# A two-layer hybrid decoder trunk: the second row block's input projection bank by bank, and its attention norms reordered

## What was changed

TensorE's list for the second row block now makes bank 0 of its input projection for all eight chunks first, then the second-level products of row block 0 (keys and values first, then queries), and only then bank 1. The second-level products of row block 1 come partly before and partly between the transposes of row block 0, where they had stood after the first scores. The single transpose of the window keys goes last, into another bank, and has its own wait. VectorE scales and rotates in smaller steps in a new order, rotates the shared rotary key once and scales it per head afterwards; ScalarE's and GpSimd's lists follow. The output norm of each row block is taken in two halves with a reciprocal root each, through the banks of `UV[0]`, and the second row block's first half is transposed before the last output chunks of row block 0.

```diff
@@ TensorE: the input projection by banks
-            def input_main(l, t, chunks):
+            def input_main(l, t, chunks, banks=range(2)):
...
-                    freed = k == 0 if t == 0 else k % 2 == 0 and k > 0
-                    for n in range(2):
+                    freed = k == 0 if t == 0 else k % 2 == 0 and k > 0 and 1 in banks
+                    for n in banks:
...
-                if chunks[-1] == KD - 1:
-                    last.then_inc(main_done, 1)
+                        if k == KD - 1:
+                            last.then_inc(main_done if n else latent_main, 1)
@@ TensorE: the order of the mixing part
                 input_tail(l, 0)
-                input_main(l, 1, range(0, 2))
+                input_main(l, 1, range(0, 4), [0])
                 transpose_latent(l, 0)
-                input_main(l, 1, range(2, 4))
-                latent_products(l, 0)
-                input_main(l, 1, range(4, KD))
+                input_main(l, 1, range(4, KD), [0])
+                kv_products(l, 0)
+                q_products(l, 0)
+                input_main(l, 1, range(0, 5), [1])
+                transpose_latent(l, 1)
+                input_main(l, 1, range(5, KD), [1])
                 input_tail(l, 1)
-                transpose_qk(l, 0, 0, 5)
-                transpose_latent(l, 1)
-
-                pe.wait_ge(qk_act, l * (2 * TB) + 2)
+                kv_products(l, 1)
+                transpose_qk(l, 0, range(4))
+                q_products(l, 1)
+                transpose_qk(l, 0, [4])
+
                 pe.wait_ge(qk_dve, l * TB + 1)
-                scores(l, 0, 0)
+                scores(l, 0, 0).then_inc(unit_freed, 2)
                 scores(l, 0, 1)
-                latent_products(l, 1)
+                pe.wait_ge(qk_act, l * (3 * TB) + 3)
                 transpose_probs(l, 0, 0)
-                scores(l, 0, 2).then_inc(unit_freed, 2)
+                scores(l, 0, 2)
...
                 values(l, 0, 2)
-                transpose_qk(l, 1, 0, 3)
+                transpose_qk(l, 1, range(0, 3))
                 transpose_probs(l, 0, 3)
-                transpose_qk(l, 1, 3, 5)
+                transpose_qk(l, 1, [3])
                 values(l, 0, 3)
...
-                for k in range(4, KD - 1):
+                transpose_norm(l, 2, 1, range(4))
+                for k in range(4, KD):
                     output_chunk(l, 0, k)
-                transpose_norm(l, 2, 1)
-                output_chunk(l, 0, KD - 1)
-                for k in range(KD):
+                for k in range(4):
                     output_chunk(l, 1, k)
-                    if k == 3:
+                transpose_norm(l, 2, 1, range(4, KD))
+                for k in range(4, KD):
+                    output_chunk(l, 1, k)
+                    if k == 4:
                         transpose_norm(l, 3, 0)
@@ VectorE: the order of the mixing part
                 latent_norm(l, 0)
                 window_sums(l, 0)
                 latent_lo(l, 0)
-                window_norm(l, 0)
+                window_scale(l, 0)
+                window_rotate(l, 0)
+                latent_norm(l, 1)
                 mla_sums(l, 0)
-                mla_norm(l, 0)
-                latent_norm(l, 1)
+                kpe_rotate(l, 0)
+                latent_lo(l, 1)
+                mla_nope(l, 0)
+                mla_rope(l, 0)
+                window_sums(l, 1)
                 qk_copies(l, 0)
-                window_sums(l, 1)
-                latent_lo(l, 1)
+                window_scale(l, 1)
+                kpe_rotate(l, 1)
+                mla_sums(l, 1)
                 maxima(l, 0, 0)
                 maxima(l, 0, 1)
-                window_norm(l, 1)
+                mla_nope(l, 1)
                 maxima(l, 0, 2)
-                mla_sums(l, 1)
+                mla_rope(l, 1)
                 latent_result(l, 0)
                 maxima(l, 0, 3)
-                mla_norm(l, 1)
+                window_rotate(l, 1)
                 qk_copies(l, 1)
@@ VectorE: new parts
+            def kpe_rotate(l, t):
+                dve.wait_ge(tail_copied, l * TB + (t + 1))
+                dve.tensor_tensor(kpe_g, kpe[:, t, :], sgain[:, SG_MK:SG_MK + ROPE], ALU.mult)
+                dve.drain()
+                dve.tensor_tensor(kpe_r, kpe_g, cs[:, t, 0, :], ALU.mult)
+                swapped(heads(kpe_t, 1), heads(kpe_g, 1), 1, t)
+                dve.drain()
+                dve.tensor_tensor(kpe_r, kpe_r, kpe_t, ALU.add)
...
+            def mla_rope(l, t):
+                q = heads(q_rope, MH)
+                tmp = heads(rot_tmp[:, 0:256], MH)
+                dve.drain()
                 dve.tensor_tensor(q, q, spread(rs_m[:, t, 0:4], ROPE), ALU.mult)
+                dve.tensor_tensor(heads(k_rope, MH), over_heads(kpe_r, MH), spread(rs_m[:, t, 4:8], ROPE), ALU.mult)
...
@@ ScalarE: the order of the mixing part
-                latent_and_window(l, 0)
+                latent_squares(l, 0)
+                swa_copies(l, 0)
+                tail_copies(l, 0)
                 latent_high(l, 0)
-                mla_parts(l, 0)
+                latent_squares(l, 1)
+                kv_squares(l, 0)
+                q_squares(l, 0)
+                latent_high(l, 1)
...
@@ GpSimd: a reciprocal root for each half of the output norm
                 if k == 2:
-                    pool.wait_ge(ss_ready, n + 2)
-                    rstd(rs_x[:, t, :], ss_x[:, t, :], consts[:, 1, 0:2], rstd_ready)
+                    for seg in range(2):
+                        pool.wait_ge(ss_ready, n + seg + 1)
+                        rstd(rs_x[:, t, seg:seg + 1], ss_x[:, t, seg:seg + 1], consts[:, 1, 0:1], out_rstd)
                     return
```

More of the change, by code:

```diff
@@ L140, in hybrid_trunk @@
         attn = sb("attn", [P, D])
-        kpe_g = attn[:, D - ROPE:D]
         kpe = heads(attn[:, 512:512 + TB * ROPE], TB)
+        kpe_sq = heads(attn[:, 640:640 + TB * ROPE], TB)
+        kpe_g, kpe_t, kpe_r = (attn[:, D - j * ROPE:D - (j - 1) * ROPE] for j in (3, 2, 1))
         xg = xn
@@ L183, in hybrid_trunk @@
         maxi = sb("maxi", [P, 2, 4])
+        mix_gain = sb("mix_gain", [P, DEPTH, KD])
         UV = [pb(f"UV{t}", [P, 2, 512]) for t in range(TB)]
@@ L202, in hybrid_trunk @@
         rstd_ready = sem("rstd_ready")
+        out_rstd = sem("out_rstd")
         xn_ready = sem("xn_ready")
@@ L224, in hybrid_trunk @@
         sum_ready = sem("sum_ready")
+        latent_main = sem("latent_main")
         main_done = sem("main_done")
@@ L233, in hybrid_trunk @@
         swa_copied = sem("swa_copied")
+        tail_copied = sem("tail_copied")
         swa_ss = sem("swa_ss")
@@ L236, in hybrid_trunk @@
         swa_used = sem("swa_used")
+        swa_ready = sem("swa_ready")
+        kv_done = sem("kv_done")
         mla_done = sem("mla_done")
@@ L257, in norm_no, with rstd_no, out_no @@
             return (l * NORMS + k) * TB + t
+        def rstd_no(l, k, t):
+            return (l * 3 + {0: 0, 1: 1, 3: 2}[k]) * TB + t + 1
+        def out_no(l, t, seg):
+            return (l * TB + t) * 2 + seg + 1
         def xn_no(l, k, t):
@@ L412, in _ @@
                 norm_rstd(l, 1, 1)
[L413 to L416, removed]
+                latent(l, 0)
+                window(l, 0)
+                latent(l, 1)
+                mla(l, 0)
+                window(l, 1)
+                mla(l, 1)
                 for k in (2, 3):
@@ L449, in norm_squares @@
                     act.wait_ge(x_ready, x_for(l, k, t, b))
-                    junk = squares[:, t * D + b * 512:t * D + (b + 1) * 512] if k == 1 else UV[t][:, b, :]
+                    junk = UV[t][:, b, :] if k == 0 else squares[:, t * D + b * 512:t * D + (b + 1) * 512]
                     act.activation(junk, x[:, t, b * 512:(b + 1) * 512], ACT.Square,
@@ L455, in norm_hi @@
                 for b in banks:
-                    src = UV[t][:, b, :]
+                    src = UV[0 if k == 2 else t][:, b, :]
                     if k == 1:
@@ L554, in ffn, with latent_squares @@
                 last_group(l, f)
-            def latent_and_window(l, t):
-                act.wait_ge(main_done, l * TB + (t + 1))
+            def latent_squares(l, t):
+                act.wait_ge(latent_main, l * TB + (t + 1))
                 if t == 0:
@@ L573, in latent_and_window, with swa_copies @@
                                ).then_inc(latent_ss, 1)
+            def swa_copies(l, t):
+                act.wait_ge(main_done, l * TB + (t + 1))
+                flat = work[:].rearrange("p a b -> p (a b)")
                 act.activation(swa_raw[:, 0:512], A[t][:, 1, :], ACT.Copy)
@@ L584, in latent_high @@
             def latent_high(l, t):
                 act.wait_ge(latent_psum, l * TB + (t + 1))
-                act.activation(act_hi[:, t, 0:3, :], UV[t][:, 1, 0:384], ACT.Copy).then_inc(latent_hi_done, 1)
-            def mla_parts(l, t):
-                act.wait_ge(mla_done, l * TB + (t + 1))
```

(144 more changed lines are left out.)

27 lines of the change are left out of this document (10 added, 17 removed).

## The program it belongs to

```python
for l in range(DEPTH):                       # DEPTH = 2, SEQ = 256, D_MODEL = 1024
    x = x + 0.5 * swiglu(rmsnorm(x, ffn1_norm[l]), ...)          # D_FF = 2816
    h = rmsnorm(x, mix_norm[l])
    c_q, c_kv, k_pe, q_s, k_s, v_s = jnp.split(h @ w_in[l], split_idx, axis=-1)  # 256|128|64|512|128|128
    q_a = rmsnorm(c_q, ...)  @ mla_w_q_b[l]      # 4 heads of 128 + 64 (rotary)
    kv_a = rmsnorm(c_kv, ...) @ mla_w_kv_b[l]    # 4 heads of 128 key + 128 value
    k_a = concat([k_nope, broadcast(k_pe)])
    q_a, k_a = rmsnorm per head of 192, then rotary on the last 64
    out_a = dense_causal_attention(q_a, k_a, v_a, mla_scale)
    q_b, k_b = rmsnorm per head of 64, then rotary           # 8 query heads, 2 key heads
    out_b = sliding_window_sink_attention(q_b, k_b, v_b, swa_sinks[l], swa_scale)
    mixed = concat([rmsnorm(out_a, ...), rmsnorm(out_b, ...)])
    x = x + mixed @ w_o[l]
    x = x + 0.5 * swiglu(rmsnorm(x, ffn2_norm[l]), ...)
return x
```

## Where the time went without the edit

| | before |
|---|---|
| median of three runs | 977.63 us |
| profiled execution's own time | 982.73 us |
| its span | 980.8 us |
| TensorE matmul busy | 956.0 us (97%) |
| VectorE busy | 638.8 us (65%) |
| ScalarE busy | 526.4 us (54%) |
| GpSimd busy | 59.7 us (6%) |
| mean granted TensorE clock | 0.989 |

### One profiled run, no edit

The page is one execution under the profiler, slowest core; times in us unless marked ns, Lnnn a source line. Parts: engine busy times, 40 slices in busy tenths (PEclk is TensorE's granted clock), DMA queues, the critical chain, the costliest instruction groups (busy, mean ns, idle before and its releaser), DMA issues. The chain is left out here.

```text
span 980.8 us, 14555 instructions
## 1 busy us (share of the span) xinstructions
PE 956.0 (97%) x4976; PEld 797.2 (81%) x4976; DVE 638.8 (65%) x929; ACT 526.4 (54%) x1006; POOL 59.7 (6%) x102
## 2 busy tenths in 40 slices
PE   5999999999899999999999999999999999999998
PEld 3888888888577888888878888888876778888887
DVE  4766666677657766666667666667777666666663
ACT  5655555564564655555545555555566655555552
POOL 3000000032102000000010000000321100000000
PEclk9999999999789999999999999999999999999999
DMA  8755555550035755555547555555501447555551
GB/s 312 243 194 182 185 190 192 190 194 3 22 97 164 249 190 185 188 192 192 175 139 254 182 187 192 192 188 176 172 1 43 156 146 236 193 192 186 186 163 43
DMA packets 45844, 165.94 MB, mean 169 GB/s; under 512 B 5184, under 2 KB 5200, under 8 KB 45808
## 3 DMA queue, kind: packets, MB, share of 16 engines
q1 hardware_dynamic: 44496, 160.98, 49.2%
q0 software_dynamic: 1168, 3.95, 1.2%
q10 hardware_dynamic: 144, 0.52, 0.1%
HBM read 164.38 MB, written 1.05 MB: 169 GB/s over the span
## 5 line engine op out<-in xcount | busy, mean ns | idle before, releaser
L725 DVE TENSOR_TENSOR wlo<-raw,whi 128x1024 fp32r<-128x1024 f32 x304 | 370.8, 1224 | 133.4 <-ACT whi L433 133.1
L433 ACT ACTIVATE whi<-raw 128x1024 fp32r<-128x1024 f32 x304 | 316.9, 1051 | 9.2 <-DMA raw<-stream 9.2
L1129 PE MATMUL UV<-acts,whi 128*128 128x512 f32 x1280 | 319.8, 392 | 0.0
L1129 PEld LDWEIGHTS UV<-acts,whi 128*128 128x128 f32 x1280 | 235.0, 188 | 48.6 <-DVE wlo L725 1.4
L1136 PEld LDWEIGHTS UV<-acts,wlo 128*128 128x128 f32 x1280 | 174.3, 190 | 12.2
L1136 PE MATMUL UV<-acts,wlo 128*128 128x256 f32 x1280 | 178.7, 282 | 0.0
L1081 PE MATMUL A<-whi,ht_hi 128*128 128x512 f32 x352 | 139.8, 397 | 0.0
L1084 PE MATMUL A<-wlo,ht_hi 128*128 128x512 f32 x352 | 139.2, 395 | 0.0
L1085 PE MATMUL A<-whi,ht_lo 128*128 128x512 f32 x352 | 139.2, 395 | 0.0
L486 ACT ACTIVATE ht_hi<-work 128x256 fp32r<-128x256 f32 x80 | 33.5, 418 | 121.9 <-DVE work L789 121.9
L474 ACT ACTIVATE work<-UV 128x256 f32<-128x256 f32 x80 | 30.7, 383 | 91.5 <-PE UV L1136 91.5
(11 more groups left out here) (156 smaller groups left out, 882.7 us busy)
## 6 DMA issues: line engine op xcount, KB each, us to landing
raw<-stream SPq DMA_DIRECT2D x304, 512.0 KB, 3.3
gain<-norm_gains POOLq DMA_DIRECT2D x6, 512.0 KB, 5.1
out<-x SPq DMA_DIRECT2D x4, 256.0 KB, 2.0
sgain<-small_gains POOLq DMA_DIRECT2D x2, 324.0 KB, 5.0
x<-x_in SPq DMA_DIRECT2D x1, 512.0 KB, 3.5
x<-x_in ACTq DMA_DIRECT2D x1, 512.0 KB, 8.6
cs<-rope POOLq DMA_DIRECT2D x1, 128.0 KB, 6.1
cgain<-col_gains POOLq DMA_DIRECT2D x2, 1.0 KB, 5.2
```

The costliest lines, as they stand in the source:

```text
L433: act.activation(whi_half(unit, half), raw[:, n % RAW, :], ACT.Copy).then_inc(hi_done, 1)
L725: dve.tensor_tensor(wlo_half(unit, half), raw[:, n % RAW, :], whi_half(unit, half).bitcast(F32), ALU.subtract).then_inc(split_done, 1)
L1129: last = pe.matmul(UV[c][:, j, :], whi_half(unit, j)[:, k * P:(k + 1) * P], acts[:, :, k, :], start=k == 0, stop=False, skip_group_check=True)
```

## Forecast, written ahead of the run

TensorE was taken to bound the kernel, busy 956.0 of 980.8 us. About 4 us of idle time and 3 to 4 us of low clock off 977.63 gave 970.5 us, with a range of 963 to 979.

## Timing with the edit

New time over old: 1.0169, so slower.

| | before | after |
|---|---|---|
| median | 977.01 us (4 runs; the fourth took 976.4 us) | 993.74 us (4 runs, 992.92 to 995.79) |
| span of the profiled execution | 980.8 us | 991.0 us |
| TensorE matmul busy | 956.0 us | 958.6 us |
| mean granted TensorE clock | 0.989 | 0.979 |

The change made the kernel slower: the ratio is 1.0169, with a 95% interval of 1.013 to 1.0207. Instruction counts and busy times of all engines hardly moved, so the time is in waits and in the clock.

The account below looks back on a forecast made before the run.

Parts of the forecast that it names:

- gave back 2 us: Row block 0's chain and attention: about 10 us of cover where it had 14, no large filler product; 2 us lost.
- the sum: Both mixing parts: about 4 us of idle time and 3 to 4 us of low clock, off 977.63 us.
- a wait of 2.5 us: Output norm, over both layers: TensorE waits 2.5 us, most of which the halved norm takes away.
- the median's share: Half clock after the gappy stretch: 3 to 4 us gained, since the fall comes in some executions only.
- The two gaps named: Just before the clock's fall: waits of 1.2 and 1.4 us go, since row block 1's second-level products and norms finish earlier.
- way to the other side: Scores to transposed probabilities, or row block 0's transposes: clock halves 17 us in each layer, about 983 us; slower at 0.06.
- The gain of some 4 us of idle time: Both mixing parts: closed TensorE waits take about 4 us off, out of gaps of about 8.5 us in all.

## Looking back

### Why the prediction was wrong

The forecast was a gain, 970.5 us with a range of 963 to 979; the kernel took 993.74, against 977.01 before. Two parts of the change, of about equal size, made it slower: one transpose group put four output chunks later (13.3 us), which the forecast did not look at, and the new order of projection and attention (11.6 us or a little more, mostly through the clock), for which it gave back 2 us.

**Main cause, left out of the sum: where the second half of row block 1's output norm is transposed.** The forecast said that halving the norm takes most of a wait of 2.5 us, and did not follow the lists past the transposes. The new order has them behind row block 1's fourth output chunk. ScalarE and VectorE take their lists in order, so both stood for 7 to 9 us in front of that half's copy and low part, with the residual add of row block 0 behind them; TensorE then had nothing left and waited 4.0 and 1.4 us in each layer, and its clock fell for 3.4 us after. With these transposes moved four chunks forward, and nothing else, the changed kernel took 980.4 us, 13.3 less and 1.0041 of the kernel before. With them moved back in the kernel before, where nothing of attention had changed, that one took 990.29 us against 974.98 (ratio 1.0133). The Trainium skill says, on the page "TensorE: Matmul & The Clock Gate", under "Architectural detail: the array is 16× 32×32, not 1× 128×128", that the queues of ScalarE and VectorE are strictly first in, first out; the trace agrees, by the idle 9.32 and 7.21 us with a ready add of VectorE's behind them.

**The wait that the halving was to remove was also misread.** The 2.5 us were five waits before different norms' transposes. Only two of them, 1.5 us together, stand before the output norm's:

```profile
298.08 1.32 PE L1094 MATMUL UV<-ident,xn 128*128 128x128 f32 x8 [0.72 <-DVE xn L748]
776.39 1.32 PE L1094 MATMUL UV<-ident,xn 128*128 128x128 f32 x8 [0.74 <-DVE xn L748]
```

With the halving and early transposes these two are gone, and the time went from 970.4 us (the moved declaration alone) to 968.77, which is less than the scatter of the runs.

**Wrong in sign: the clock in attention.** The forecast took it that fewer gaps just before the fall would take the fall away, and put 3 to 4 us on that as the median's share. There was hardly such a share: the kernel before had a mean clock of 0.995 or more in 33 of the 42 runs timed beside the experiments, and of 0.991 or less, with 982 to 986 us, in only 9; the profiled execution, with its 17 us at half clock, was one of that slower kind. The two gaps named (1.2 and 1.4 us, before row block 1's transposes) did close. But the second-level products of row block 1 had been the large work behind row block 0's first scores. Without them TensorE waited 1.06 us for the first probabilities, and right behind that wait, 15 us earlier than before, the clock went from 1.00 to 0.50. In the kernel with the new attention order and the early transposes it stayed there 17.1 us in both layers, and the mean clock was 0.984 or less in 10 of 10 runs. That order costs 11.6 us: 980.4 us with it, 968.77 without. Two matmuls of no use put into the gap gave 5.7 us back (974.7 us) and raised the mean clock of the profiled execution from 0.979 to 0.993. So filling the gap helps, and the clock rose with it; that this gap alone starts the fall is not shown, since 6.8 us at half clock remained in each layer, behind the next wait of 1.03 us, which no run filled.

**The forecast's way to the other side** was this stretch of scores and transposes without large work, with the clock down for 17 us in both layers and 983 us in all. The clock did just that, but the case stood at a chance of 0.06 together with all other slower ones. That its 983 us lies close to the 980.4 us of the kernel with early transposes is in part luck: the order cost more than was reckoned, and a declaration that the forecast did not know of gave 6.7 us back.

**A rule of a page that bears on it.** "TensorE: Matmul & The Clock Gate" (Trainium skill, Part 1) names two states of the clock, 1.2 and 2.4 GHz; the 0.50 and 1.00 of the windows agree, and values between are windows with a change in them. Under "Terms" it reckons the penalty as the time at the low clock times one half. By that the reordered kernel with early transposes lost 20.6 us of its 979.7 (clock 0.979), and the kernel with the old attention 1.9 of its 967.8 (clock 0.998), 18.7 us less; the spans differ by 11.9. The two kernels differ in their waits too, so this is no test of the rule. That part of the slow stretch runs beside chains through ScalarE and VectorE, which half a clock on TensorE doesn't lengthen, would fit, but is argued and not tried.

**Missed: a moved declaration.** The change also moves the declaration of the small tile `mix_gain` behind all other tiles, which puts the hidden rows' tiles 64 bytes lower. Neither the description of the change nor the forecast mentions it. Alone in the kernel before it took the time to 970.4 us from 977.1 (ratio 0.9942): the down projections' matmuls took 392, 392 and 389 ns for 397, 396 and 395.

**The account.** From 977.1: the declaration, 6.7 off; the halved norm, 1.6 off; the attention and projection order, 11.6 on; the late transposes, 13.3 on. Each of these is the difference of two neighbours in one chain of kernels, so that they end at 993.74 is no check of them; the late transposes alone were measured a second time, in the kernel before. The gain of some 4 us of idle time that the forecast expected of closed gaps is inside the 11.6, as far as it came, and outweighed.

### What to carry to other kernels

When an instruction on TensorE is moved later in its list, look at every engine that waits for it, and at what stands behind that wait in their lists: here four output chunks of delay on one transpose group held up an add that was ready, and cost 13 us. A profiled execution can be of the rarer kind: before the recovery of something that it shows is put into the forecast, look in how many of the timed runs it occurs. A small wait of TensorE is worth closing only if large matmuls are not taken from another place for it: here what the clock did after a bare stretch of small matmuls cost more than the wait. And change tile declarations on their own, since here a shift of 64 bytes brought 6.7 us, about as much as the whole change was forecast to bring.

### What the runs showed of the hardware that was not expected

- Where tiles lie matters a little: with all tiles from `cs` on 64 bytes lower, down-projection matmuls went from 397, 396 and 395 to 392, 392 and 389 ns, while the other large group (`acts` and `whi`, whose tiles did not move) stayed at 391. Of these matmuls' operands only the stationary one, the hidden rows, had moved; whether its address does it, or what other engines do with the moved tiles, is open. The weight loads' own 188 to 189 ns did not change.
- The clock fell with gaps of hardly over 1 us each. The same list of waits (0.7, 1.15 and 1.4 us) was followed by 17 us at half clock in layer 0 of the profiled execution of the kernel before, and by none in layer 0 of the kernel with the old attention and the halved norm.
